# The mixer's first weight multiplied in three float32r passes, its low parts written by GpSimd

## The chip, the cores and the metric

One core of a Trainium2 chip runs the whole program. The metric is the device time of one execution in microseconds. One execution is also recorded by the hardware profiler; the trace gives each instruction's start and duration in microseconds from the span's start, by engine: PE is TensorE, PEld its weight loads, DVE is VectorE, ACT is ScalarE, POOL is GpSimd, SP the engine that issues the transfers.

## The reference, cut to what matters

256 tokens of width 1024 pass a first block (two layers) and a second block (two layers), all in float32. The change touches the mixer of each layer of the first block, above all `proj`:

```python
mod = c_act @ w_ada[l] + b_ada[l]
h = modulate(rms_norm(x, mixer_norm_g[l]), sh1, sc1)
proj = h @ w_in[l]                       # 256 x 1024 times 1024 x 3584
u_conv = proj[..., :2 * D_CONV]          # 1024 columns: value and gate of the conv branch
u_pool = proj[..., 2 * D_CONV:2 * D_CONV + D_POOL]
gate_a, gate_b = jnp.split(jax.nn.sigmoid(proj[..., 2 * D_CONV + D_POOL:]), N_BRANCHES, axis=-1)
y_a = conformer_conv_branch(u_conv, ...) # gated product, depthwise conv of 31 taps, layer norm, silu, matmul
y_b = pool_branch(u_pool, ...)           # window means of 2, 4, 8, 16 tokens, less the token; matmul
mixed = gate_a * y_a + gate_b * y_b
x = x + g1[:, None, :] * (mixed @ w_out[l])
```

## The kernel before

Activations are kept transposed: feature on the 128 partitions, 256 tokens along the free axis, so a tensor of width 1024 is 8 slices (`k`) of 128x256. TensorE multiplies a 128x128 weight block by a slice of 256 columns.

Weights pass through `ring`, four slots of 24 KB per partition. SP issues their transfers in a fixed order of units; a slot is loaded again once it has been released. In a mixer layer the units are: 3, 6, 7, 10, 11 for `w_in` (`WIN_1`; three groups of 256 output columns each, the last one two), 4, 5, 8, 9, 12 for `w_ada` (768 columns each), 14 for the two branches' output weights, 15 and 18 for `w_out`, and 13, 16, 17 for the next layer's `w_ada`.

The order of work on each engine is written out by hand; semaphores (`S.h`, `S.proj`, `S.ev` and so on) tie the engines together, and each engine takes its instructions in order. In the in-projection of one layer:

- TensorE runs 14 groups `i` of two 128-column halves, each half 8 products in float32 (`project`, L703; the first half is written out at L1133). Group `i` uses PSUM bank `i % 4`. It waits before group 4 for the first gated product, before group 6 for the second, and before others for ScalarE's evictions. Between groups it sums adaLN units (L720). Behind group 11 it sums the convolutions for the layer norm (L1151), one product as each convolution ends, and behind group 12 the squares (L1157). Behind group 13 it waits for the window means (`S.pooled`).
- ScalarE adds the shift to the normalized slices (L1571), then evicts the groups: sigmoid for the conv gates (L1696), a copy for the pool branch (L1701), sigmoids for the two branch gates (L1706).
- VectorE normalizes (L2082), multiplies adaLN units 4 and 5 by the condition (L2030 once and L2033 seven times a unit, 128x768), then for each pair of conv channels blocks a gated product (`glu`, L2157) and two convolutions: `conv(c)` is one L2163 and 30 dependent multiply-adds L2167 over 128x256. Then come the layer norm (L2185, L2189, L2191), with adaLN units between, and the branches' joins (L2195, L2204, L2212).
- GpSimd waits for the pool branch's evictions (`S.ev` of 4), then makes the window sums (L2860 to L2869, 11.45 us), and later adds the two gated branches (L2873).

The second block already splits weights this way: ScalarE rounds a piece of 128x1024 to float32r (L1583), VectorE subtracts it from the weight for the low part (L2088), and TensorE makes three passes, high by high, high by low, low by high.

Of the kernel before, what the change touches and what calls it, by code (L numbers as in the profile page):

```python
# [105 lines left out]
def mix_pieces():  # L106
# [32 lines left out]
         "upad pooled yb_t yb ya_t ya mix o_t xm").split()  # L139
# [14 lines left out]
def build(nc, a, out, scratch):  # L154
    with ExitStack() as ctx:
# [15 lines left out]
        act = sb("act", [P, 2, 2, T])  # L171
        bias = sb("bias", [P, NH, T])
# [92 lines left out]
        ring_lo = nc.alloc_sbuf_tensor_at("ring_lo", [P, RING, BUF], F32R, offset=ring_at)  # L265

# [430 lines left out]
        def _(pe):  # L697
# [399 lines left out]
            for l in range(L):  # L1097
# [13 lines left out]
                for i in range(14):  # L1111
                    u, g = divmod(i, 3)
                    unit = WIN_1[u]
                    if g != 1:
                        wait_landed(pe, 0, l, unit, parts=(g // 2,))
                    if i == 13:

                        wait_landed(pe, 0, l, unit, parts=(1,))
# [10 lines left out]
                    for c in range(2):  # L1129
                        if i == 0 and c == 0:  # L1130
                            for k in range(KD):
                                pe.wait_ge(S.h, k + 1)
                                mm(ps[:, 0, 0:T], w3(unit)[:, 0, k, 0:P], hk(k), start=(k == 0), stop=(k == KD - 1))  # L1133
                        else:
                            last = project(ps[:, i % 4, c * T:(c + 1) * T],
                                           lambda k: w3(unit)[:, g, k, c * P:(c + 1) * P], hk)
                            if l and i == 1 and c == 0:
                                last.then_inc(in_e, 1)
                    last.then_inc(S.proj, 1)
# [399 lines left out]
        def _(eng):  # L1539
# [18 lines left out]

            tables = itertools.count()
# [119 lines left out]
            for l in range(L):  # L1679
# [13 lines left out]
                shift(0, 0, 3)  # L1693
                for pair in range(2):
                    eng.wait_ge(S.proj, 2 + 2 * pair)
                    act_(sg[:, 2 * pair:2 * pair + 2, :], ps[:, 1 + 2 * pair, :].rearrange("p (c t) -> p c t", c=2),  # L1696
                         ACT.Sigmoid).then_inc(S.ev, 1)
                for pair in range(2):
# [3 lines left out]
                         ACT.Identity).then_inc(S.ev, 1)  # L1702
                for i in range(6, 14):
# [3 lines left out]
                         ACT.Sigmoid).then_inc(S.ev, 1)  # L1707
                    if i == 11:
# [304 lines left out]
        def _(eng):  # L2013
# [123 lines left out]
            for l in range(L):  # L2137
# [12 lines left out]
                if l:  # L2150
                    eng.drain().then_inc(in_e, 1)
                v_.memset(vpad[:, :, 0:PAD], 0.0)
# [674 lines left out]
        def _(eng):  # L2827
# [18 lines left out]
            for l in range(L):  # L2846
# [6 lines left out]
                own(g_.memset(w2[:, :, 0:UPAD], 0.0))  # L2853
# [92 lines left out]
```

## Time and profile before

| | |
|---|---|
| Time, median of 3 runs | 2038.87 us (2038.61 to 2039.55) |
| Profiled execution | 2038.24 us, span 2036.2 us |
| TensorE busy | 1951.9 us (96%), 12075 matmuls |
| VectorE busy | 1284.8 us (63%) |
| ScalarE busy | 726.5 us (36%) |
| GpSimd busy | 70.3 us (3%) |
| TensorE's granted clock, mean | 0.975 |
| In-projection, layer 0 | about 42 to 160 us |
| In-projection, layer 1 | about 504 to 614 us |

The shares are means over the whole span. The change is inside the two in-projections, so what it is worth has to be read there.

### The profile page before, as it was taken

The page shows a single profiled execution, that of the slowest core. Times are in us where ns is not written, and L with a number is a line of the kernel's source. Part 1 is how long each engine was busy: PE and PEld are TensorE (multiplying, and loading weights), DVE is VectorE, ACT ScalarE, POOL GpSimd, SP SyncE. Part 2 cuts the span into 40 slices and gives each one's busy share as a digit, 9 for nine tenths or more (in the row PEclk, how much of TensorE's full clock was granted, in tenths as well). Part 3 has the DMA queues.
Part 4 walks back from the last instruction along what each step waited for, and adds up shares of the span by engine and source line. Part 5 has one row for each costly group of instructions (what it writes and reads, how often), then busy time and mean ns, then how long its engine had stood idle before and what let it go on. Part 6 is the DMA issues. An engine that isn't in the chain of part 4 may idle for free.

```text
span 2036.2 us, 30613 instructions
## 1 busy us (share of the span) xinstructions
PE 1951.9 (96%) x12075; PEld 1575.9 (77%) x12075; DVE 1284.8 (63%) x2016; ACT 726.5 (36%) x1230; POOL 70.3 (3%) x111
## 2 busy tenths in 40 slices
PE   7999899998999899998999999999999999999998
PEld 7878644554888645555999888899989998888997
DVE  5899433335999423435788757666668887575555
ACT  2011222223021222224433556544463436555444
POOL 0101000000101000000000002000000000210000
PEclk7999799999999799999999999999999999999999
DMA  8939799996948799998599842667638995526651
GB/s 313 375 114 330 311 390 411 406 413 246 341 132 321 304 413 402 416 410 313 201 330 347 271 125 83 229 237 259 214 125 296 327 346 145 145 72 206 200 186 41
DMA packets 266961, 547.04 MB, mean 269 GB/s; under 512 B 31042, under 2 KB 187212, under 8 KB 242252
## 3 DMA queue, kind: packets, MB, share of 16 engines
q1 hardware_dynamic: 266828, 545.19, 73.9%
q8 instruction: 92, 1.51, 0.3%
q14 instruction: 41, 0.34, 0.0%
HBM read 544.08 MB, written 4.22 MB: 269 GB/s over the span
## 4 chain that ended last, share of the span: by engine, by line
PE 72%; DVE 15%; issue 4%; ACT 4%; SPq 2%; DMA 2%; POOL 0%; DVEq 0%; ACTq 0%; POOLq 0%
PE ps L837 11%; PE ps L761 10%; PE ps L703 9%; PE ps L734 6%; PE ps L736 6%; PE ps L735 6%; PE ps L922 6%; DVE acc L2033 5%; PE ps L789 3%; DVE arena L2167 3%; DVE wsp L2088 2%; PE ps L906 2%; PE ps L720 2%; SPq L438 2%; ACT wsp L1583 1%
## 5 line engine op out<-in xcount | busy, mean ns | idle before, releaser
L2088 DVE TENSOR_TENSOR wsp<-ring,wsp 128x1024 fp32r<-128x1024 f32 x264 | 321.6, 1224 | 185.7 <-ACT wsp L1583 178.7
L734 PE MATMUL ps<-hsp,wsp 128*128 128x256 f32 x1408 | 401.1, 285 | 5.1 <-DVE hsp L2565 3.1
L735 PE MATMUL ps<-hsp,wsp 128*128 128x256 f32 x1408 | 398.4, 283 | 0.0
L736 PE MATMUL ps<-hsp,wsp 128*128 128x256 f32 x1408 | 398.3, 283 | 0.0
L1583 ACT ACTIVATE wsp<-ring 128x1024 fp32r<-128x1024 f32 x264 | 278.1, 1057 | 334.6 <-PE ps L736 244.3
L703 PE MATMUL ps<-arena,ring 128*128 128x256 f32 x1280 | 287.8, 386 | 6.2 <-PE ps L703 2.8
L703 PEld LDWEIGHTS ps<-arena,ring 128*128 128x128 f32 x1280 | 246.4, 194 | 42.7 <-issue 5.0
L734 PEld LDWEIGHTS ps<-hsp,wsp 128*128 128x128 f32 x1408 | 270.0, 192 | 8.1 <-issue 3.7
L735 PEld LDWEIGHTS ps<-hsp,wsp 128*128 128x128 f32 x1408 | 270.2, 192 | 0.7
L736 PEld LDWEIGHTS ps<-hsp,wsp 128*128 128x128 f32 x1408 | 270.1, 192 | 0.0
L761 PE MATMUL ps<-wsp,asp 128*128 128x512 f32 x1056 | 255.0, 394 | 1.7 <-DVE wsp L2088 0.2
L837 PE MATMUL ps<-ring,hpick 128*64 128x512 f32 x1024 | 231.2, 605 | 7.4 <-issue 7.4
L761 PEld LDWEIGHTS ps<-wsp,asp 128*128 128x128 f32 x1056 | 194.2, 188 | 49.3 <-DVE wsp L2088 9.7
L2033 DVE SCALAR_TENSOR_TENSOR acc<-ring,cvec,acc 128x768 f32<-128x768 f32 x196 | 199.6, 1018 | 10.2 <-DVE wsp L2088 3.6
L837 PEld LDWEIGHTS ps<-ring,hpick 128*64 128x64 f32 x1024 | 75.0, 140 | 156.0 <-issue 156.0
L2424 DVE TENSOR_REDUCE rt<-ps 64x1 f32<-64x2 f32 x64 | 10.1, 158 | 205.4 <-PE ps L864 204.4
L2361 DVE SCALAR_TENSOR_TENSOR x<-ps,mod,x 128x256 f32<-128x256 f32 x256 | 106.6, 478 | 49.6 <-PE ps L907 48.0
L2167 DVE SCALAR_TENSOR_TENSOR arena<-arena,vec 128x256 f32<-128x256 f32 x240 | 127.2, 530 | 8.6
L922 PE MATMUL ps<-ring,turned_e 128*64 128x512 f32 x512 | 116.9, 598 | 0.0
L1640 ACT ACTIVATE silu_e<-ps 128x256 f32<-128x256 f32 x32 | 12.3, 383 | 216.2 <-PE ps L837 216.2
L2415 DVE TENSOR_TENSOR y_low<-ps,y_high 128x512 fp32r<-128x512 f32 x64 | 44.3, 692 | 70.5 <-ACT y_high L1633 70.5
L922 PEld LDWEIGHTS ps<-ring,turned_e 128*64 128x64 f32 x512 | 33.9, 136 | 60.1 <-issue 59.9
(260 smaller groups left out, 2547.1 us busy)
## 6 DMA issues: line engine op xcount, KB each, us to landing
ring<-in_w_expert_gate_dram SPq DMA_DIRECT2D x64, 1024.0 KB, 8.9
ring<-in_w_expert_up_dram SPq DMA_DIRECT2D x64, 1024.0 KB, 11.0
ring<-in_w_expert_down_dram SPq DMA_DIRECT2D x64, 1024.0 KB, 10.3
ring<-in_ada_w_dram SPq DMA_DIRECT2D x48, 1152.0 KB, 9.1
ring<-in_ffn_w_gate_dram SPq DMA_DIRECT2D x44, 1024.0 KB, 11.8
ring<-in_ffn_w_up_dram SPq DMA_DIRECT2D x44, 1024.0 KB, 14.2
ring<-in_ffn_w_down_dram SPq DMA_DIRECT2D x44, 1024.0 KB, 5.1
ring<-in_w_ada_dram SPq DMA_DIRECT2D x32, 1152.0 KB, 11.4
```

The costliest lines, as they stand in the source:

```text
L703: last = mm(dst, wk(k), rhs(k), start=(k == 0), stop=(k == n - 1))
L734: mm(dst, hi, v_hi, start=start, stop=False, skip_group_check=True)
L735: mm(dst, hi, v_lo, start=False, stop=False, skip_group_check=True)
L736: return mm(dst, lo, v_hi, start=False, stop=stop, skip_group_check=True)
L761: last = mm(yps(hf, dh), tok, w[:, wide_cols(dh)], start=start, stop=(final and c == 1 and tok is t_lo), skip_group_check=True)
L837: last = mm(ps[halves(t), i % 2, :], hpick[:, m % 2, k, i % 2 * P + CAP * t:i % 2 * P + CAP * (t + 1)], w3(unit)[:, 0:2, k, :], start=(k = ...
L922: last = mm(ps[halves(t), 4 + dh, :], turned_e[:, i % 2, c, halves(t)], wdown(unit)[:, c, wide_cols(dh)], start=(c == 0), stop=(c == 1))
L1583: act_(split_part(at % SPLITS, 0, n), piece(unit, n), ACT.Identity).then_inc(S.whi, 1)
L2033: last = v_.scalar_tensor_tensor(acc[:, slot, :], w[:, k, :], cond[:, k:k + 1], acc[:, slot, :], ALU.mult, ALU.add)
L2088: v_.tensor_tensor(split_part(at % SPLITS, 1, n), piece(unit, n), split_part(at % SPLITS, 0, n, F32), ALU.subtract).then_inc(S.wlo, 1)
L2167: last = v_.scalar_tensor_tensor(cv[:, c, :], vpad[:, c, j:j + T], vB[:, j * KC + c:j * KC + c + 1], cv[:, c, :], ALU.mult, ALU.add)
L2361: last = v_.scalar_tensor_tensor(x[:, k, :], ps[:, bank, c * T:(c + 1) * T], mod[:, 40 + k:41 + k], x[:, k, :], ALU.mult, ALU.add)
```

## The change

Each of the two layers' in-projections (the 14 groups above) goes from one float32 product to three float32r passes. A piece is 128x1024 of a `w_in` group: four k slices of 256 columns, 28 pieces a layer. For each piece ScalarE writes the rounded high part into one of five buffers (`in_high`), GpSimd subtracts it from the weight and writes the rounded low part over the weight in the ring (`ring_lo`, the same addresses), and TensorE runs 24 passes of 256 columns. The five high buffers lie in `bias` and `silu`, and ScalarE waits for TensorE to have used piece p - 5. ScalarE rounds the tokens' slices as well, each right behind its shift, and VectorE subtracts for their low part (8 instructions of 128x256, between `normalize` and the adaLN units). TensorE no longer waits for the transfers; ScalarE does. GpSimd's 28 subtractions stand ahead of its wait for the pool branch, so its window sums come behind them. In layer 1 ScalarE rounds pieces 0 and 1 ahead of the shift.

```diff
--- before.py
+++ after.py
@@ -136,7 +136,7 @@
 SMALL_1, SMALL_2 = 4, 5
 
 MIXER = ("vec_t ada_acc ada_sum ada_mod ada_part sq sum std rstd hn h proj ev v conv ln1 lnc lnq ln2 lnd lnz lns "
-         "upad pooled yb_t yb ya_t ya mix o_t xm").split()
+         "upad pooled yb_t yb ya_t ya mix o_t xm hhi hlo mhi mlo mused").split()
 EXPERTS = ("log_t log lexp ht_t hth htl sel rank route gsel gath_t gath gathl cs_t cs_m cs upd dnd sil act at_t at "
            "selt_t selt yh yl sc_t xs xd wrank wsel wgt_t wgt wgath_t wgath wcs yg").split()
 SECOND = ("vec_t ada_acc ada_sum ada_mod ada_part hn h hl whi wlo wused sil act prod ph yq ysq sd px xsd dx xT "
@@ -169,6 +169,7 @@
         silu = sb("silu", [P, 2, 2, T])
         silu_at = nc.sbuf_base - 4 * 4 * T
         act = sb("act", [P, 2, 2, T])
+        bias_at = nc.sbuf_base
         bias = sb("bias", [P, NH, T])
         bias_rows = bias[:].rearrange("p h t -> p (h t)")[0:NH, 0:384]
         acc = sb("acc", [P, 2, COLS])
@@ -263,6 +264,21 @@
 
 
         ring_lo = nc.alloc_sbuf_tensor_at("ring_lo", [P, RING, BUF], F32R, offset=ring_at)
+        in_hi = nc.alloc_sbuf_tensor_at("in_hi", [P, 3, PIECE], F32R, offset=bias_at + 4 * PIECE)
+        in_hi_2 = nc.alloc_sbuf_tensor_at("in_hi_2", [P, 2, PIECE], F32R, offset=silu_at)
+        mix_h_hi = nc.alloc_sbuf_tensor_at("mix_h_hi", [P, KD, T], F32R, offset=arena_at + 4 * (ARENA + KD * T))
+        mix_h_lo = nc.alloc_sbuf_tensor_at("mix_h_lo", [P, KD, T], F32R, offset=arena_at + 4 * ARENA)
+        HIGH_IN, PIECES_IN = 5, 28
+
+        def in_piece(v, p):
+
+            u, g = divmod(p // 2, 3)
+            at = g * KD * 256 + p % 2 * PIECE
+            return v[:, WIN_1[u] % RING, at:at + PIECE]
+
+        def in_high(p):
+            n = p % HIGH_IN
+            return in_hi[:, n, :] if n < 3 else in_hi_2[:, n - 3, :]
 
         xt = x[:].rearrange("p k t -> p (k t)").rearrange("p (h d) -> p h d", h=TH)
         diag = std[:, 0:TH * P].rearrange("p (h n) -> p h n", h=TH)
@@ -1111,11 +1127,6 @@
                 for i in range(14):
                     u, g = divmod(i, 3)
                     unit = WIN_1[u]
-                    if g != 1:
-                        wait_landed(pe, 0, l, unit, parts=(g // 2,))
-                    if i == 13:
-
-                        wait_landed(pe, 0, l, unit, parts=(1,))
                     if i == 4:
                         pe.wait_ge(S.v, 1)
                     elif i == 5:
@@ -1126,17 +1137,24 @@
                         pe.wait_ge(S.ev, 2)
                     elif i >= 8:
                         pe.wait_ge(S.ev, i - 5)
-                    for c in range(2):
-                        if i == 0 and c == 0:
-                            for k in range(KD):
-                                pe.wait_ge(S.h, k + 1)
-                                mm(ps[:, 0, 0:T], w3(unit)[:, 0, k, 0:P], hk(k), start=(k == 0), stop=(k == KD - 1))
-                        else:
-                            last = project(ps[:, i % 4, c * T:(c + 1) * T],
-                                           lambda k: w3(unit)[:, g, k, c * P:(c + 1) * P], hk)
-                            if l and i == 1 and c == 0:
-                                last.then_inc(in_e, 1)
-                    last.then_inc(S.proj, 1)
+                    for half in range(2):
+                        p = 2 * i + half
+                        pe.wait_ge(S.mlo, p + 1)
+                        for n in range(4):
+                            k = 4 * half + n
+                            if i == 0:
+                                pe.wait_ge(S.hlo, k + 1)
+                            for c in range(2):
+                                dst, at = ps[:, i % 4, c * T:(c + 1) * T], n * 256 + c * P
+                                w_hi, w_lo = in_high(p)[:, at:at + P], in_piece(ring_lo, p)[:, at:at + P]
+                                mm(dst, w_hi, mix_h_hi[:, k, :], start=(k == 0 and c == 0), stop=False,
+                                   skip_group_check=True)
+                                mm(dst, w_hi, mix_h_lo[:, k, :], start=False, stop=False, skip_group_check=True)
+                                last = mm(dst, w_lo, mix_h_hi[:, k, :], start=False, stop=(k == KD - 1),
+                                          skip_group_check=True)
+                                if l and i == 1 and k == 6 and c == 0:
+                                    last.then_inc(in_e, 1)
+                        last.then_inc(S.proj if half else S.mused, 1)
                     if g == 2 or i == 13:
                         pe.wait_ge(S.proj, i + 1)
                         release(pe, unit)
@@ -1556,6 +1574,23 @@
                 eng.wait_ge(S.sum, n + 1)
                 act_(std[:, 0:T], ps[:, bank, 0:T], ACT.Sqrt, bias=eps[:, 0:1], scale=1.0 / D).then_inc(S.std, 1)
 
+            def in_high_part(l, p):
+
+                u, g = divmod(p // 2, 3)
+                landed_part = 1 if g == 2 or p == PIECES_IN - 1 else 0
+                if p % 2 == 0 or p == PIECES_IN - 1:
+                    wait_landed(eng, 0, l, WIN_1[u], parts=(landed_part,))
+                q = p - HIGH_IN
+                if q >= 0:
+                    eng.wait_ge(S.proj if q % 2 else S.mused, q // 2 + 1)
+                act_(in_high(p), in_piece(ring, p), ACT.Identity).then_inc(S.mhi, 1)
+
+            def in_highs(l, done):
+
+                for p in (2 * done + HIGH_IN - 2, 2 * done + HIGH_IN - 1):
+                    if p < PIECES_IN:
+                        in_high_part(l, p)
+
             tables = itertools.count()
 
             def table(kind):
@@ -1690,21 +1725,37 @@
                 if l:
                     eng.drain().then_inc(in_e, 1)
                 table(ACT.Sigmoid)
-                shift(0, 0, 3)
+                if l:
+                    in_high_part(l, 0)
+                    in_high_part(l, 1)
+                eng.wait_ge(S.ada_mod, units_in(2))
+                for k in range(KD):
+                    eng.wait_ge(S.hn, k + 1)
+                    act_(h[:, k, :], h[:, k, :], ACT.Identity, bias=mod[:, k:k + 1]).then_inc(S.h, 1)
+                    eng.wait_ge(S.h, k + 1)
+                    act_(mix_h_hi[:, k, :], h[:, k, :], ACT.Identity).then_inc(S.hhi, 1)
+                for p in range(2 if l else 0, HIGH_IN):
+                    in_high_part(l, p)
+                in_highs(l, 1)
                 for pair in range(2):
                     eng.wait_ge(S.proj, 2 + 2 * pair)
                     act_(sg[:, 2 * pair:2 * pair + 2, :], ps[:, 1 + 2 * pair, :].rearrange("p (c t) -> p c t", c=2),
                          ACT.Sigmoid).then_inc(S.ev, 1)
+                    in_highs(l, 2 + 2 * pair)
+                    if pair == 0:
+                        in_highs(l, 3)
                 for pair in range(2):
                     eng.wait_ge(S.proj, 5 + pair)
                     eng.wait_ge(S.upad, 1)
                     act_(upad[:, 2 * pair:2 * pair + 2, UPAD:], ps[:, pair, :].rearrange("p (c t) -> p c t", c=2),
                          ACT.Identity).then_inc(S.ev, 1)
+                    in_highs(l, 5 + pair)
                 for i in range(6, 14):
                     eng.wait_ge(S.proj, i + 1)
                     gate, j = (ga, i - 6) if i < 10 else (gb, i - 10)
                     act_(gate[:, 2 * j:2 * j + 2, :], ps[:, i % 4, :].rearrange("p (c t) -> p c t", c=2),
                          ACT.Sigmoid).then_inc(S.ev, 1)
+                    in_highs(l, i + 1)
                     if i == 11:
 
                         for c in range(KC):
@@ -2149,6 +2200,10 @@
                 normalize(0)
                 if l:
                     eng.drain().then_inc(in_e, 1)
+                for k in range(KD):
+                    eng.wait_ge(S.hhi, k + 1)
+                    v_.tensor_tensor(mix_h_lo[:, k, :], h[:, k, :], mix_h_hi[:, k, :].bitcast(F32), ALU.subtract
+                                     ).then_inc(S.hlo, 1)
                 v_.memset(vpad[:, :, 0:PAD], 0.0)
                 v_.tensor_copy(cnext[:], cvec[:, 0:KD] if l < L - 1 else cvec[:, KD:2 * KD])
 
@@ -2851,6 +2906,10 @@
                 eng.wait_ge(S.upad, 1)
                 own(g_.memset(w1[:, :, 0:UPAD], 0.0))
                 own(g_.memset(w2[:, :, 0:UPAD], 0.0))
+                for p in range(PIECES_IN):
+                    eng.wait_ge(S.mhi, p + 1)
+                    g_.tensor_tensor(in_piece(ring_lo, p), in_piece(ring, p), in_high(p).bitcast(F32), ALU.subtract
+                                     ).then_inc(S.mlo, 1)
                 eng.wait_ge(S.ev, 4)
 
                 src = upad
```

## Rows read from the trace of the kernel before

**Rows 1.** Chain of waits, layer 0, 60 to 150 us: start, duration, engine, line.
```profile
138.72 0.50 DVE arena L2167
...
141.87 1.10 PE ps L1151 x2
```

**Rows 2.** VectorE in order of time, layer 0: start, duration, instruction, idle before.
```profile
52.93 0.62 DVE L2030 TENSOR_SCALAR acc<-ring,cvec 128x768 f32<-128x768 f32 x1 [7.73 <-DMA ring<-in_w_ada_dram]
...
61.64 0.62 DVE L2030 TENSOR_SCALAR acc<-ring,cvec 128x768 f32<-128x768 f32 x1 [0.63 <-DMA ring<-in_w_ada_dram]
...
71.13 15.59 DVE L2167 SCALAR_TENSOR_TENSOR arena<-arena,vec 128x256 f32<-128x256 f32 x30
...
87.80 21.97 DVE L2167 SCALAR_TENSOR_TENSOR arena<-arena,vec 128x256 f32<-128x256 f32 x30
...
153.61 1.75 DVE L2189 RECIPROCAL std<-std 128x256 f32<-128x256 f32 x1 [1.21 <-ACT std L1716]
```

**Rows 3.** TensorE in order of time, layer 0 (96 records are 48 products).
```profile
115.54 20.96 PE L703 MATMUL ps<-arena,ring 128*128 128x256 f32 x96 [0.45 <-PE ps L703]
...
141.87 1.10 PE L1151 MATMUL ps<-arena,ones 128*128 128x256 f32 x2 [3.53 <-DVE arena L2167]
```

**Rows 4.** Chain of waits, layer 1, at the layer-norm sums.
```profile
596.06 1.98 PE ps L1151 x8
```

**Rows 5.** TensorE in order of time: two float32r passes behind each other.
```profile
282.23 0.28 PE L906 MATMUL ps<-eturn,y_high 128*128 128x256 f32 x1
282.35 0.28 PE L907 MATMUL ps<-eturn,y_low 128*128 128x256 f32 x1
```

**Rows 6.** GpSimd in order of time: the subtraction of 128x1024, layer 0.
```profile
103.44 2.41 POOL L2869 TENSOR_TENSOR arena<-arena 128x1024 f32<-128x1024 f32 x1
```

**Rows 7.** Chain of waits, layer 0, beside GpSimd's work.
```profile
94.57 2.11 DVE arena L2167
...
103.66 2.48 DVE arena L2167
```

**Rows 8.** Multiply-adds of L2167 in two stretches: us, VectorE busy (instructions), clock.
```profile
94.40:105.85 11.45, 11.10 (x11) 1.00 0.96 318
111.00:122.45 11.45, 10.66 (x23) 1.00 0.53 174
```

**Rows 9.** The convolution's first instruction: count, ns minimum/median/maximum.
```profile
L2163 DVE TENSOR_SCALAR arena<-arena,vec x8: 402/411/2297, 70.7 to 580.8; 128x256 f32<-128x256 f32 x8
```

**Rows 10.** VectorE by shape: a float32 write and an fp32r write of 128x512.
```profile
L2102 DVE TENSOR_TENSOR asp<-silu,asp 128x512 fp32r<-128x512 f32 x44 | 30.1, 685 | 0.0
...
L2157 DVE TENSOR_TENSOR arena<-arena,ps 128x512 f32<-128x512 f32 x4 | 2.7, 684 | 0.5 <-DVE acc L2033 0.5
```

**Rows 11.** ScalarE by shape: rounded weights, h, rounded tokens.
```profile
L1583 ACT ACTIVATE wsp<-ring 128x1024 fp32r<-128x1024 f32 x264 | 278.1, 1057 | 334.6 <-PE ps L736 244.3 <-PE ps L761 47.5 <-DMA ring<-in_ffn_w_up_dram 42.4
...
L1571 ACT ACTIVATE arena<-arena,mod 128x256 f32<-128x256 f32 x32 | 13.2, 495 | 27.6 <-DVE arena L2082 27.6
...
L1820 ACT ACTIVATE hsp<-arena 128x256 fp32r<-128x256 f32 x16 | 6.3, 422 | 0.1
```

**Rows 12.** ScalarE in order of time: h of layer 0, a table's first use in layer 1.
```profile
42.37 3.30 ACT L1571 ACTIVATE arena<-arena,mod 128x256 f32<-128x256 f32 x8 [24.77 <-DVE arena L2082]
...
503.26 0.20 ACT L1564 ACTIVATE none<-eps 128x1 f32<-128x1 f32 x1
```

**Rows 13.** VectorE in order of time, layer 1.
```profile
503.76 3.26 DVE L2082 SCALAR_TENSOR_TENSOR arena<-x,gs,std 128x256 f32<-128x256 f32 x8
...
507.88 0.62 DVE L2030 TENSOR_SCALAR acc<-ring,cvec 128x768 f32<-128x768 f32 x1 [0.49 <-DMA ring<-in_w_ada_dram]
...
516.78 0.62 DVE L2030 TENSOR_SCALAR acc<-ring,cvec 128x768 f32<-128x768 f32 x1 [0.84 <-DMA ring<-in_w_ada_dram]
...
581.27 15.59 DVE L2167 SCALAR_TENSOR_TENSOR arena<-arena,vec 128x256 f32<-128x256 f32 x30
```

**Rows 14.** TensorE by stretch: us, busy (records), granted clock, DMA.
```profile
141.80:146.00 4.20, 4.13 (x11) 0.59 0.91 321
```

## Prediction

> **What bounds the kernel now.** The change lives in the in-projection of each of the two mixer layers, so I read that stage. First the chain of waits over 40 to 160 us (layer 0) [rows 1]: behind a weight transfer it enters VectorE and stays there, multiply-add after multiply-add of the depthwise convolution (L2167, 0.50 us each), until TensorE takes over at 141.87. Then VectorE in order of time [rows 2]: it waits 7.7 us for a transfer, and from 52.93 on it is busy without a gap worth the name, with two adaLN units of eight instructions and four convolutions of 31 (the first 30 multiply-adds stand there; the third and fourth take 15.59 us like them). Of waits the rows note 0.63 us for a transfer and, well behind the convolutions, 1.21. TensorE in order of time says the same from the other side [rows 3]: its matmuls of groups 0 to 11 are done at 136.5, and it then sits idle for 3.53 us until the last convolution is there. In layer 1 the two engines end together: TensorE comes to the layer-norm sums at 596.06 and runs them through in 1.98 us [rows 4], of which the last quarter needs the fourth convolution, over at 596.9 [rows 13]. So the stage is a tie that VectorE wins by a hair. A shorter TensorE gives nothing here, and each microsecond added to VectorE is paid in full.
>
> **What TensorE saves.** A float32 product of 128x128 by 256 columns is two records: 96 records took 20.96 us [rows 3], 0.218 each, 0.437 a product. A float32r pass over 256 columns starts every 0.12 us [rows 5], so three are 0.36. Per layer 14x2x8 = 224 products: 97.8 us before, 672 x 0.12 = 80.6 after, 17 us less per layer. By the paragraph above at most 0.8 us of it (layer 1) is on the path, and only if VectorE moved up, which nothing here makes it do.
>
> **What GpSimd's 28 pieces cost.** Each piece is a subtraction of 128x1024, and the trace holds one of just that operation and size: L2869, 2.41 us [rows 6]. What matters is what VectorE does meanwhile. The convolution's multiply-adds run at 0.50 us in the chain, but the one that meets L2869 takes 2.48 us, and the one that meets the first 128x1084 addition of L2860 takes 2.11 [rows 7]. In the 11.45 us of GpSimd's work VectorE finishes 11 multiply-adds, in 11.45 us without it 23 [rows 8]. So an instruction of VectorE stands still until GpSimd's is through; then one runs, then GpSimd's next. The whole convolution that meets this work takes 21.97 us against 15.59 for each of the others [rows 2]. The convolution's first instruction, with one input, is caught too (2297 ns at most, median 411 [rows 9]). Nearly all of VectorE's work from 52.93 to the end of the convolutions is of the kinds that stand still: the adaLN multiply-adds and the convolutions read two SBUF tensors. The exceptions are the two gated products (one operand in PSUM, 0.7 us each), too short to matter.
>
> Price of a piece, h: 2.48 - 0.50 = 1.98 us. Lower bound: scaled from the addition, (2.11 - 0.50) x 1024/1084 = 1.52. Upper bound: the whole of L2869's 2.41. I take 1.98, the row of the same operation and size. That the piece is written as fp32r is not in any GpSimd row; on VectorE such a write costs the same as a plain one (685 against 684 ns for 128x512 [rows 10]), so I add nothing.
>
> The Trainium skill (GPSIMD Engine Reference, 2.1 Instruction dispatch, with the clock of its section 1) puts a two-input GpSimd loop at no less than about 2.5 cycles per element at 1.2 GHz. An estimate from that page is 2.13 us a piece, a little over the row's 1.98; the sum below would then end at about 2156 instead of 2148.
>
> **Layer 0.** ScalarE now makes, per token slice, h and then its rounded copy, the second waiting for the first: 0.50 + 0.42 = 0.92 us, eight of them 7.4 [rows 11], from 42.4 to 49.7 (before: 45.7 [rows 12]). VectorE's eight low halves of the tokens follow within that and 0.4 us more, and are hidden by its wait until 52.93. The first high part (1.06 us [rows 11]) is there at 50.8, so GpSimd's piece 0 runs 50.8 to 52.8, while VectorE waits: free. The other 27 fall in VectorE's busy time: ScalarE keeps five pieces ahead of TensorE, TensorE stops at group 6 for the second gated product (behind the first convolution), by when pieces 0 to 16 may be done, and the last 11 follow at TensorE's 24 x 0.12 = 2.9 us each in the convolutions after. None can slip behind the last one. 27 x 1.98 = 53.5, less the wait of 0.63 that vanishes: +52.9. The convolutions end at 194 instead of 141.9.
>
> **Layer 1.** Here pieces 0 and 1 are rounded ahead of h, so GpSimd takes them just as VectorE normalizes (503.76 to 507.0 [rows 13]). Two holds, 4.0 us, put its last slice at 511. ScalarE is free of its table's first use at 503.5 [rows 12] and of the two pieces at 505.6; eight pairs of 0.92 would end at 513.0, and the slices that come late make it about 513.8. The last low half is 0.4 later, and with the small instructions behind it the first adaLN unit starts at about 514.9 instead of 507.88 [rows 13]: +7.0, two holds included. 26 more pieces: 51.5. The wait of 0.84 [rows 13] vanishes, and TensorE was 0.8 us the later one here: 7.0 + 51.5 - 0.84 - 0.8 = +56.9.
>
> **What I cost at nothing.** ScalarE gains 28 x 1.06 + 8 x 0.42 = 33 us a layer; it waits for TensorE most of the stage, and TensorE now waits for VectorE; uncovered, it would be those 33. GpSimd's window sums (11.45 us [rows 8]) stand behind the 28 pieces, and TensorE waits for them after group 13. The first convolution ends near 118 (86.7 [rows 2] and 16 holds), the 28th piece is through 33 us later, near 151 (11 pieces at 2.9), the sums near 163, covered by the convolutions up to 194; uncovered they cost 11.5. They hold VectorE as before, so nothing changes there. No DMA is added; ring slots are freed by TensorE, later than before in groups 0 to 6 but ahead of the convolutions' end. ScalarE now waits for unit 6 to land before it evicts the first gate; the gated product needs that only behind two adaLN units that are themselves late. Behind the convolutions VectorE is the path again: the third adaLN unit starts at once and ends 9.5 us later. Group 12 is 1.2 us shorter, which can take the 1.21 us wait [rows 2] of layer 0. Against that TensorE will have been idle for tens of us: after only 3.5 us idle it was granted 0.59 of its clock for the next 4.2 us [rows 14]. I let these two cancel; at the lower level throughout, group 12 would take 11.5 us, and the overshoot would be some 5 us a layer.
>
> **Sum.** 52.9 + 56.9 = 110 us on the profiled execution's 2038.24 us (span 2036.2, 2.0 around it; the median of the three runs is 2038.87): 2148. In terms of the price: 55 h + 0.8 (27 holds and -0.6 in layer 0; 28 holds, 3.0 of the start that are not holds, -0.8 and -0.8 in layer 1).
>
> **Rivals.**
> 1. The forecast: holds of about 1.98 us add up on VectorE. 2148; 2123 with h = 1.52, 2172 with h = 2.41. Chance 0.86.
> 2. Not slower: GpSimd's subtractions do not hold VectorE (the rounded output, or operands in place, go another way than L2869). The convolutions then end where they did. Layer 0 gains the 1.2 us wait, layer 1 loses 3.0 at its start, less 0.8 of waiting and 0.8 of tie: 2038.24 - 1.2 + 1.4 = 2038. It decides from h = 0.06 down (4.1 us, 0.2% of the time, less 0.8, over 55). Against it stand the two rows of 7 and the halved count of 8. Chance 0.03. By the Trainium skill (SBUF — State Buffer, Who interferes with whom) a GpSimd instruction that reads SBUF and a VectorE one with two SBUF inputs take turns whole, the later one blocked; by that rule this rival can't be, and the trace agrees (2.48 against 0.50 us).
> 3. Faster: TensorE is the true bound and VectorE has room; both layers would give 17 us, 2004. The 3.53 us of idle TensorE in layer 0 speak against it. Chance 0.02.
> 4. A piece is much dearer than L2869, as a rounded write from GpSimd is unmeasured: at 3 us, 55 x 3 + 0.8 = 166, 2204. Nothing speaks for it but the lack of a row. Chance 0.08. The last 0.01 is for something unseen.
>
> Of the unknown costs, h alone gives 2123 to 2172; three pieces more or fewer that meet an idle VectorE are 6 us, the low clock up to 10. Range 2114 to 2180. A measurement of this kernel tells 0.2%, 4.1 us, from no change. Slower 0.95, same 0.03, faster 0.02.
>
> **What would show it.** The 56 subtractions at 2.0 to 3.1 us each on GpSimd; the median multiply-add of the convolution still near 0.5 but many at 2.4 to 2.5; four convolutions that together take about 105 us instead of 69; TensorE idle for tens of us ahead of the layer-norm sums; layer 0's last sum near 194 and layer 1's some 110 us later than 596. It would be wrong if the long multiply-adds are few, if GpSimd's pieces run late and fall behind the convolutions, or if a piece takes much over 2.4 us.

## The result, and the profile after

The changed kernel takes 2151.36 us (median of four runs, 2150.36 to 2153.43) against 2038.88 of the kernel before (four runs, 2038.61 to 2039.55): a ratio of 1.0554, with a 95% interval of 1.0539 to 1.0568. Its profiled execution took 2150.64 us with a span of 2148.6, 112.4 us more than the one of before. The prediction was 2148.

The profile's first part is the place to begin: TensorE lost 15 us of busy time (1951.9 before), GpSimd gained 148 (70.3), and VectorE, which got only 16 small instructions more, gained 116 (1284.8).

```profile
PE 1936.5 (90%) x12523; PEld 1585.0 (74%) x12523; DVE 1400.5 (65%) x2032; ACT 786.5 (37%) x1302; POOL 218.4 (10%) x167
...
L2222 DVE SCALAR_TENSOR_TENSOR arena<-arena,vec 128x256 f32<-128x256 f32 x240 | 192.6, 803 | 8.6
...
L2911 POOL TENSOR_TENSOR ring_lo<-ring,in_hi 128x1024 fp32r<-128x1024 f32 x56 | 148.0, 2668 | 82.4 <-ACT in_hi L1586 82.4
```

The two groups of instructions under it (mean ns behind the busy time) say where: the convolution's multiply-adds, L2222 (L2167 before), average 803 ns where one takes 0.50 us in the chain of [rows 1], and the 56 subtractions of GpSimd, L2911, are new.

The chain of waits of the changed kernel shows one multiply-add after another (start, duration); it answers to [rows 7].

```profile
105.51 0.50 DVE arena L2222
...
106.03 2.70 DVE arena L2222
...
108.75 2.50 DVE arena L2222
...
111.27 0.49 DVE arena L2222
```

GpSimd in order of time gives the reason for the change of pace at 106.03: its next two pieces start then. After a second long wait the last eleven follow from 128.06 on; the last piece ends at 159.9 and the window sums begin.

```profile
106.03 4.93 POOL L2911 TENSOR_TENSOR ring_lo<-ring,in_hi 128x1024 fp32r<-128x1024 f32 x2 [13.69 <-ACT in_hi L1586]
...
128.06 5.09 POOL L2911 TENSOR_TENSOR ring_lo<-ring,in_hi 128x1024 fp32r<-128x1024 f32 x2 [11.47 <-ACT in_hi L1586]
...
157.54 2.34 POOL L2911 TENSOR_TENSOR ring_lo<-ring,in_hi 128x1024 fp32r<-128x1024 f32 x1 [0.83 <-ACT in_hi L1586]
159.84 5.95 POOL L2919 TENSOR_TENSOR arena<-arena 128x1084 f32<-128x1084 f32 x4
```

The table by stretches, in the same two lengths as [rows 8], counts VectorE's instructions (us, busy and count, TensorE's granted clock): 23 in 11.45 us without GpSimd, 8 beside its pieces.

```profile
94.40:105.85 11.45, 10.66 (x23) 0.69 0.75 275
105.99:117.44 11.45, 11.20 (x8) 0.90 0.54 174
```

VectorE in order of time shows what that makes of the stage: four convolutions in layer 0, the normalization and the start of the first adaLN unit in layer 1, and the last convolution there.

```profile
94.57 23.87 DVE L2222 SCALAR_TENSOR_TENSOR arena<-arena,vec 128x256 f32<-128x256 f32 x30
...
119.52 31.93 DVE L2222 SCALAR_TENSOR_TENSOR arena<-arena,vec 128x256 f32<-128x256 f32 x30
...
151.96 28.08 DVE L2222 SCALAR_TENSOR_TENSOR arena<-arena,vec 128x256 f32<-128x256 f32 x30
...
180.40 15.59 DVE L2222 SCALAR_TENSOR_TENSOR arena<-arena,vec 128x256 f32<-128x256 f32 x30
...
560.80 7.43 DVE L2133 SCALAR_TENSOR_TENSOR arena<-x,gs,std 128x256 f32<-128x256 f32 x8
...
571.20 0.62 DVE L2081 TENSOR_SCALAR acc<-ring,cvec 128x768 f32<-128x768 f32 x1
...
695.68 15.59 DVE L2222 SCALAR_TENSOR_TENSOR arena<-arena,vec 128x256 f32<-128x256 f32 x30
```

Only the last convolution of each layer, with GpSimd through, takes the 15.59 us of [rows 2]. TensorE in order of time has its last layer-norm sums of layer 0 at 196.04 instead of 141.87 [rows 3]: 54.2 us later. It stood idle for 22.8 and 14.7 us ahead of the last two pairs.

```profile
180.10 1.22 PE L1169 MATMUL ps<-arena,ones 128*128 128x256 f32 x2 [22.81 <-DVE arena L2222]
196.04 1.22 PE L1169 MATMUL ps<-arena,ones 128*128 128x256 f32 x2 [14.72 <-DVE arena L2222]
```

In layer 1 the normalization starts 57.0 us late (560.80 against 503.76 [rows 13]) and the last convolution ends at 711.27 instead of 596.86 (581.27 + 15.59 [rows 13]): 114.4 us late, 57.4 of them from this layer.

### The profile page after: what moved, and what is told of

The parts are those of the page before. It is cut to its first block, busy times and chain, and to the rows that moved or that the text cites. A ratio compares the mean times of both kernels' runs of the same rounds, so it can differ in the third digit from the quotient of the medians.

```text
span 2148.6 us, 31685 instructions
## 1 busy us (share of the span) xinstructions
PE 1936.5 (90%) x12523; PEld 1585.0 (74%) x12523; DVE 1400.5 (65%) x2032; ACT 786.5 (37%) x1302; POOL 218.4 (10%) x167
## 4 chain that ended last, share of the span: by engine, by line
PE 65%; DVE 24%; issue 4%; ACT 4%; SPq 2%; DMA 1%; POOL 0%; DVEq 0%; ACTq 0%; POOLq 0%
PE ps L853 10%; DVE arena L2222 9%; PE ps L777 9%; DVE acc L2084 7%; PE ps L750 6%; PE ps L752 5%; PE ps L751 5%; PE ps L938 5%; PE ps L719 4%; PE ps L805 3%; DVE wsp L2139 2%; PE ps L922 2%; SPq L454 1%; PE ps L736 1%; PE ps L923 1%
## 5 line engine op out<-in xcount | busy, mean ns | idle before, releaser
L2084 DVE SCALAR_TENSOR_TENSOR acc<-ring,cvec,acc 128x768 f32<-128x768 f32 x196 | 237.4, 1211 | 10.2 <-DVE wsp L2139 3.6
L2222 DVE SCALAR_TENSOR_TENSOR arena<-arena,vec 128x256 f32<-128x256 f32 x240 | 192.6, 803 | 8.6
L1150 PE MATMUL ps<-mix_h_hi,in_hi 128*128 128x256 f32 x448 | 137.1, 306 | 46.0 <-DVE arena L2212 23.2
L2911 POOL TENSOR_TENSOR ring_lo<-ring,in_hi 128x1024 fp32r<-128x1024 f32 x56 | 148.0, 2668 | 82.4 <-ACT in_hi L1586 82.4
L2960 POOL TENSOR_TENSOR arena<-arena,stat 128x512 f32<-128x512 f32 (+1 forms) x32 | 34.0, 1081 | 1139.0 <-DVE stat L2788 1139.0
L1152 PE MATMUL ps<-mix_h_lo,in_hi 128*128 128x256 f32 x448 | 134.2, 300 | 0.0
L1153 PE MATMUL ps<-mix_h_hi,ring_lo 128*128 128x256 f32 x448 | 133.6, 298 | 0.0
L1150 PEld LDWEIGHTS ps<-mix_h_hi,in_hi 128*128 128x128 f32 x448 | 94.3, 210 | 47.5 <-DVE arena L2212 23.6
```

The source lines that it names most:

```text
L1150: mm(dst, w_hi, mix_h_hi[:, k, :], start=(k == 0 and c == 0), stop=False, skip_group_check=True)
L1152: mm(dst, w_hi, mix_h_lo[:, k, :], start=False, stop=False, skip_group_check=True)
L2084: last = v_.scalar_tensor_tensor(acc[:, slot, :], w[:, k, :], cond[:, k:k + 1], acc[:, slot, :], ALU.mult, ALU.add)
L2222: last = v_.scalar_tensor_tensor(cv[:, c, :], vpad[:, c, j:j + T], vB[:, j * KC + c:j * KC + c + 1], cv[:, c, :], ALU.mult, ALU.add)
L2911: g_.tensor_tensor(in_piece(ring_lo, p), in_piece(ring, p), in_high(p).bitcast(F32), ALU.subtract).then_inc(S.mlo, 1)
```

## The experiments

Theory A is the prediction's: each subtraction of GpSimd makes VectorE stand still, for about 2 us. Theory B: the rest of the change (ScalarE's new work, the order, the waits) is what slows the stage. Theory C, once A stood against B: VectorE is slowed by GpSimd's traffic in SBUF whatever its own operands are, against A in the sharper form that it is held because its *second* operand in SBUF is. The runs of the kernel before beside the ten had medians of 2037.87 to 2039.0.

**GpSimd's subtraction taken out.** The rest of the change stays; the low parts of the weight are left out, and the third pass reads the high part again.

```diff
-  w_hi, w_lo = in_high(p)[:, at:at + P], in_piece(ring_lo, p)[:, at:at + P]
+  w_hi = w_lo = in_high(p)[:, at:at + P]
...
-  g_.tensor_tensor(in_piece(ring_lo, p), in_piece(ring, p), in_high(p).bitcast(F32), ALU.subtract
-                   ).then_inc(S.mlo, 1)
+  g_.memset(in_piece(ring_lo, p)[:, 0:1].bitcast(F32), 0.0).then_inc(S.mlo, 1)
```

> The changed kernel, but GpSimd's 28 subtractions a layer become memsets of one column, with the same waits and signals, and TensorE's third pass reads the high part once more; the low parts of the weight are left out of the computation. Theory A (GpSimd's subtraction makes VectorE stand still, about 2 us a piece): the convolutions end where they did before the change, layer 0 gains the wait of 1.2 us behind them and layer 1 loses about 3 us at its start: 2036 to 2043 us. Theory B (VectorE is slowed by the rest of the change: ScalarE's rounding, three passes reading SBUF, the waits behind pieces): nearly all of the loss stays, 2130 to 2151 us.

Measured: 2046.61 us (2045.81 to 2047.34), 1.0041 [1.0027, 1.0055]. B falls: 104.7 us of the 112.5 go with the subtraction alone. A's figure was too low by 4 us. VectorE in order of time shows why:

```profile
73.11 15.59 DVE L2222 SCALAR_TENSOR_TENSOR arena<-arena,vec 128x256 f32<-128x256 f32 x30
...
121.82 21.94 DVE L2222 SCALAR_TENSOR_TENSOR arena<-arena,vec 128x256 f32<-128x256 f32 x30
...
507.12 3.25 DVE L2133 SCALAR_TENSOR_TENSOR arena<-x,gs,std 128x256 f32<-128x256 f32 x8
```

The convolutions run at their old 15.59; the 21.94 of one convolution beside the window sums has moved from the second [rows 2] to the fourth. What is left is outside the holds: the first gated product waited 2.28 us for ScalarE, and in layer 1 the first adaLN unit started 8.9 us after the normalization (516.01), where before it was 4.1 [rows 13], since the tokens' low parts wait for ScalarE's pairs.

**Half of each subtraction.** GpSimd works on 512 of a piece's 1024 columns; the third pass reads the high part, as above.

```diff
...
+  g_.tensor_tensor(in_piece(ring_lo, p)[:, 0:512], in_piece(ring, p)[:, 0:512],
+                   in_high(p)[:, 0:512].bitcast(F32), ALU.subtract).then_inc(S.mlo, 1)
```

> The same, but each subtraction keeps 512 of its 1024 columns (and TensorE's third pass reads the high part, so the low parts are left out). Theory A: the price of a piece is GpSimd's time on it. 512 columns took 1.26 us in GpSimd's sums of the kernel before, so a hold of 1.0 to 1.25 us, 55 of them and 0.8: 2094 to 2108 us. Theory B: 2130 to 2151 us.

Measured: 2092.85 us (two runs, 2090.53 and 2095.16), 1.0269 [1.0246, 1.0293]; just under A's range and far from B's.

```profile
L2911 POOL TENSOR_TENSOR ring_lo<-ring,in_hi 128x512 fp32r<-128x512 f32 x56 | 83.9, 1520 | 110.3 <-ACT in_hi L1586 110.3
```

Over the run without subtraction it costs 46.2 us, the whole one 104.7: by 55 held pieces 0.84 and 1.90 us. The time grows with the length of GpSimd's instruction.

**The kernel before, with idle subtractions.** 28 subtractions a layer of `x` from `x`'s other half into a spare buffer, which nobody waits for; the results are not used.

```diff
...
+  for p in range(28):
+      if p % 3 == 0:
+          own.wait()
+      own(g_.tensor_tensor(spare[:, p % 3, :], x_flat[:, 0:PIECE], x_flat[:, PIECE:2 * PIECE], ALU.subtract))
```

> The kernel before, with 28 subtractions of 128x1024 a layer added on GpSimd from the start of the normalization on. They read two halves of x and write a spare buffer that nobody reads, and nobody but GpSimd's own window sums waits for them. Theory A: all 28 stand in VectorE's way. In layer 0 some 8 meet the normalization, push it past the wait until 52.93 by about 9 us, and 20 cost 1.98 each; in layer 1 all 28 cost 1.98: 2130 to 2146 us. Theory B: GpSimd's work costs VectorE nothing, 2038 to 2043 us.

Measured: 2138.09 us (2137.54 and 2138.64), 1.0491 [1.0470, 1.0512], in A's range. Nothing of the change but the subtractions is in this kernel, and it loses 99 us. VectorE in order of time:

```profile
42.05 13.70 DVE L2085 SCALAR_TENSOR_TENSOR arena<-x,gs,std 128x256 f32<-128x256 f32 x8
...
58.55 21.11 DVE L2036 SCALAR_TENSOR_TENSOR acc<-ring,cvec,acc 128x768 f32<-128x768 f32 x7
...
105.79 33.74 DVE L2170 SCALAR_TENSOR_TENSOR arena<-arena,vec 128x256 f32<-128x256 f32 x30
...
140.62 15.59 DVE L2170 SCALAR_TENSOR_TENSOR arena<-arena,vec 128x256 f32<-128x256 f32 x30
```

Here GpSimd starts at once, so that the normalization (3.26 in [rows 13]), both adaLN units (7.42 without GpSimd) and the first convolution are held, and nothing behind them.

**VectorE subtracts.** The 28 subtractions go to VectorE, between the adaLN units and, from the ninth, after every third tap of the convolutions.

```diff
...
+  def in_low(p):
+      eng.wait_ge(S.mhi, p + 1)
+      v_.tensor_tensor(in_piece(ring_lo, p), in_piece(ring, p), in_high(p).bitcast(F32), ALU.subtract
+                       ).then_inc(S.mlo, 1)
...
-  for p in range(PIECES_IN):
-      eng.wait_ge(S.mhi, p + 1)
-      g_.tensor_tensor(in_piece(ring_lo, p), in_piece(ring, p), in_high(p).bitcast(F32), ALU.subtract
-                       ).then_inc(S.mlo, 1)
```

> The changed kernel with the 28 subtractions of a layer done by VectorE itself, spread between its adaLN units and the taps of the convolutions; GpSimd does none. The same subtraction takes VectorE 1.22 us in the second block. Theory A: VectorE pays 1.25 us a piece instead of 1.98, two pieces of layer 0 hidden in its wait: 32.5 and about 36 us, 2102 to 2112 us, faster than the changed kernel with less help. Theory B: the rest of the change costs what it did and VectorE's work comes on top, 2200 us or more.

Measured: 2101.74 us (2096.62 to 2101.96), 1.0313 [1.0296, 1.0331], just under A's range. VectorE in order of time, a piece between taps:

```profile
78.75 1.22 DVE L2234 TENSOR_TENSOR ring_lo<-ring,in_hi 128x1024 fp32r<-128x1024 f32 x1
79.89 1.52 DVE L2223 SCALAR_TENSOR_TENSOR arena<-arena,vec 128x256 f32<-128x256 f32 x3
81.33 1.22 DVE L2234 TENSOR_TENSOR ring_lo<-ring,in_hi 128x1024 fp32r<-128x1024 f32 x1
```

From one piece to the next are 2.58 us, of which three taps take 1.56 (0.52 each): a piece costs VectorE 1.0 us when it does the work itself, and about 2.0 when GpSimd does it. The "off-loaded" subtraction is dearer for VectorE than its own.

**The convolution's running sum in PSUM.** On top of the change the multiply-adds of a convolution take and leave their sum in a free stretch of PSUM, so that only one operand and no result is in SBUF; the last tap writes SBUF.

```diff
+  part = ps[:, 7, T:2 * T]
...
-  last = v_.scalar_tensor_tensor(cv[:, c, :], vpad[:, c, j:j + T],
-                                 vB[:, j * KC + c:j * KC + c + 1], cv[:, c, :],
+  last = v_.scalar_tensor_tensor(cv[:, c, :] if j == TAPS - 1 else part, vpad[:, c, j:j + T],
+                                 vB[:, j * KC + c:j * KC + c + 1], part,
                                  ALU.mult, ALU.add)
```

> The changed kernel, but the convolutions' running sum lies in PSUM (half of bank 7) and only the last tap writes SBUF, so that a multiply-add reads one SBUF tensor instead of two. GpSimd's pieces are as they were. Theory A, in the form that the second SBUF operand is what is held: no multiply-add of the convolutions stands still any more, not for pieces and not for the window sums (6.4 us a layer before). The holds in the adaLN units remain, 23 us in layer 0 and 18 and the late start in layer 1: 2066 to 2082 us. Theory C: GpSimd's traffic slows VectorE whatever its operands are: 2145 to 2160 us, no change.

Measured: 2078.03 us (2075.93 to 2080.83), 1.0193 [1.0178, 1.0209]: A holds, C falls. VectorE and then GpSimd in order of time:

```profile
53.91 17.48 DVE L2084 SCALAR_TENSOR_TENSOR acc<-ring,cvec,acc 128x768 f32<-128x768 f32 x7
...
95.09 15.19 DVE L2225 SCALAR_TENSOR_TENSOR ps<-arena,vec,ps 128x256 f32<-128x256 f32 x29
...
112.02 15.19 DVE L2225 SCALAR_TENSOR_TENSOR ps<-arena,vec,ps 128x256 f32<-128x256 f32 x29
```

```profile
105.58 4.75 POOL L2914 TENSOR_TENSOR ring_lo<-ring,in_hi 128x1024 fp32r<-128x1024 f32 x2 [13.91 <-ACT in_hi L1586]
111.33 4.77 POOL L2914 TENSOR_TENSOR ring_lo<-ring,in_hi 128x1024 fp32r<-128x1024 f32 x2 [1.00 <-ACT in_hi L1586]
```

GpSimd runs its pieces at 105.58 and 111.33 as before, and the 29 multiply-adds beside them take 15.19 us, the pace of an undisturbed one; the adaLN units, whose sums are still in SBUF, are held as before (17.48 where 7.42 is undisturbed).

The edit takes two things of a multiply-add out of SBUF, the second operand and the result. The last tap of a convolution parts them: it takes its sum from PSUM and writes SBUF. Beside a piece it takes 0.48 us too, so the operand is what is held and not the result.

```profile
143.58 0.48 DVE L2225 SCALAR_TENSOR_TENSOR arena<-arena,vec,ps 128x256 f32<-128x256 f32 x1
```

```profile
142.85 4.75 POOL L2914 TENSOR_TENSOR ring_lo<-ring,in_hi 128x1024 fp32r<-128x1024 f32 x2 [0.99 <-ACT in_hi L1586]
```

**The adaLN units in PSUM too.** The running sums of the two adaLN units ahead of the convolutions go to PSUM as well.

```diff
...
-  last = v_.scalar_tensor_tensor(acc[:, slot, :], w[:, k, :], cond[:, k:k + 1], acc[:, slot, :], ALU.mult, ALU.add)
+  last = v_.scalar_tensor_tensor(whole if k == KD - 1 else part, w[:, k], cond[:, k:k + 1], part, ALU.mult, ALU.add)
```

> As the run before, and the running sums of the two adaLN units ahead of the convolutions lie in PSUM too (banks 6 and 7). Theory A: only the normalization of layer 1 and VectorE's eight low parts can still be held. Against the run without subtractions (2046.6) the window sums' 6.4 us a layer go as well, and layer 1 starts about 1.5 us later: 2031 to 2041 us, about the kernel before. Theory C: 2145 to 2160 us.

Measured: 2045.64 us (2038.51 to 2045.89), 1.0026 [1.0012, 1.0040]. 105.7 of the 112.5 us are back with all of the change's arithmetic in place, but A's figure was too low by 5 us. In its trace the adaLN unit behind the convolutions, still in SBUF, now meets the window sums (9.61 us instead of 7.42), and in layer 1 the first adaLN unit starts 10.4 us after the normalization, whose eight instructions take 7.44, held by the two early pieces.

**The kernel before with the convolution in PSUM**, and nothing else changed.

> The kernel before, with only the convolutions' running sum in PSUM. Theory A: the window sums no longer hold the second convolution (21.97 us should be near 16). In layer 0 TensorE's groups end at 136.5, so some 4 us are to be had there; in layer 1 TensorE is the later one already, and nothing is: 2033 to 2037 us. Theory C: 2038 to 2040 us, no change.

Measured: 2032.96 us (seven runs, 2031.46 to 2035.01), 0.9970 [0.9958, 0.9981]: 0.3% faster than the kernel before, at the lower end of A's range. VectorE, then GpSimd, in order of time:

```profile
88.11 15.19 DVE L2170 SCALAR_TENSOR_TENSOR ps<-arena,vec,ps 128x256 f32<-128x256 f32 x29
```

```profile
95.50 5.58 POOL L2863 TENSOR_TENSOR arena<-arena 128x1084 f32<-128x1084 f32 x4 [52.58 <-ACT arena L1701]
```

The second convolution, 21.97 us in [rows 2] beside the window sums, takes the same as the others.

**Both in PSUM, and the start mended.** On top of the last but one: no early pieces in layer 1, the tokens' low parts on GpSimd, the first gate's eviction ahead of ScalarE's wait for a transfer.

```diff
-  if l:
-      in_high_part(l, 0)
-      in_high_part(l, 1)
...
-      v_.tensor_tensor(mix_h_lo[:, k, :], h[:, k, :], mix_h_hi[:, k, :].bitcast(F32), ALU.subtract)
...
+      g_.tensor_tensor(mix_h_lo[:, k, :], h[:, k, :], mix_h_hi[:, k, :].bitcast(F32), ALU.subtract)
```

> As the run with both sums in PSUM, and three changes of order: no piece is rounded ahead of h in layer 1, GpSimd subtracts the tokens' low parts instead of VectorE, and ScalarE evicts the first gate before it waits for unit 6. Theory A: VectorE then has less to do than in the kernel before and is not held, its convolutions end 6 us earlier in either layer, and TensorE's 17 us shorter groups are done by then: 2022 to 2032 us, below both kernels. Theory C: 2140 us or more.

Measured: 2041.60 us (eleven runs, 2037.41 to 2044.30), 1.0011 [1.0002, 1.0020]. The expectation failed by nearly 10 us. VectorE in order of time, layer 0 and then layer 1:

```profile
136.58 0.48 DVE L2226 SCALAR_TENSOR_TENSOR arena<-arena,vec,ps 128x256 f32<-128x256 f32 x1
...
140.35 9.91 DVE L2089 SCALAR_TENSOR_TENSOR acc<-ring,cvec,acc 128x768 f32<-128x768 f32 x7
...
597.09 10.13 DVE L2089 SCALAR_TENSOR_TENSOR acc<-ring,cvec,acc 128x768 f32<-128x768 f32 x7
...
638.12 0.88 DVE L2263 SCALAR_TENSOR_TENSOR arena<-ps,vec,arena 128x256 f32<-128x256 f32 x2 [2.58 <-PE ps L719]
```

The convolutions end 4.8 us ahead of before in layer 0 and 2.8 in layer 1. Then the next adaLN unit, in SBUF, meets the window sums and loses 2.5 and 2.7 us, and behind it, in layer 1, VectorE waits for TensorE (1.99 and 2.58 us, against one wait of 1.30 before). The order costs VectorE a hold of its own as well: beside GpSimd's low parts of the tokens the normalization takes 4.67 and 4.66 us instead of 3.26. TensorE by stretches in layer 1 (us, busy, granted clock: 1.00 is the upper of its two levels, 0.50 the lower, and a mean lies between):

```profile
594.00:625.00 31.00, 26.44 (x156) 0.87 0.75 260
625.00:660.00 35.00, 33.86 (x155) 0.92 0.84 313
```

The kernel before has 1.00 and 0.94 in the stretches of the same work (596 to 625 and 625 to 656).

**The window sums moved back between the pieces.** Two kernels: the last one with GpSimd's window sums after its 14th piece, or after its 20th (`p == 20`). Rival D is that what is left is TensorE's.

```diff
   for p in range(PIECES_IN):
+      if p == 14:
+          eng.wait_ge(S.ev, 4)
...
       eng.wait_ge(S.mhi, p + 1)
```

> As the run before it (2041.6), but GpSimd makes its window sums after its 14th piece and no longer after its 28th, so that they fall into the convolutions, which have their running sums in PSUM and are not held. A: the third adaLN unit, which took 9.91 and 10.13 us beside the window sums, is back at 7.42 in both layers; 5 us go, 2034 to 2039. Rival D: what is left is TensorE's, which waits 5 us for the last convolution and then runs at the lower clock; the window sums only change places with other work: 2040 to 2046, and above 2042 if the 14 pieces behind them now come late for TensorE.

> The same with the window sums after the 20th piece. A: as after the 14th, 2034 to 2039, as long as they end before the last convolution. D: 2040 to 2046; if the pieces behind them come late for TensorE, more of it shows here than after the 14th, since fewer products are left to make up for it.

Measured: 2049.41 us (2043.32 to 2049.69), 1.0051 [1.0039, 1.0063], and 2044.35 (2041.92 to 2046.28), 1.0035 [1.0022, 1.0048]. A's times fall. The second lies in D's range; the first lies 3.4 us above it, on the side of D's clause about late pieces. VectorE, then TensorE, of the second kernel in order of time:

```profile
142.03 1.42 DVE L2244 SCALAR_TENSOR_TENSOR arena<-ps,arena 128x256 f32<-128x256 f32 x4 [5.32 <-PE ps L1169]
...
144.24 7.41 DVE L2089 SCALAR_TENSOR_TENSOR acc<-ring,cvec,acc 128x768 f32<-128x768 f32 x7
```

```profile
126.30 0.55 PE L1150 MATMUL ps<-mix_h_hi,in_hi 128*128 128x256 f32 x1 [6.79 <-POOL ring_lo L2936]
126.64 0.42 PE L1152 MATMUL ps<-mix_h_lo,in_hi 128*128 128x256 f32 x1
126.86 0.42 PE L1153 MATMUL ps<-mix_h_hi,ring_lo 128*128 128x256 f32 x1
```

The adaLN unit is back at 7.41, as A said. But TensorE waits 6.79 us for the pieces behind the window sums, and its passes then start 0.22 us apart instead of the 0.12 of [rows 5], at a granted clock of 0.50 from 126.3 to 128.5, the lower level. The convolutions are done at 136.7 and VectorE waits 5.32 us for the sums. That the late pieces should cost more after the 20th than after the 14th, as the expectation had it, was the wrong way round. In layer 0 TensorE's waits for pieces come to 18.5 and 18.6 us, against 11.8 with the window sums last, so they do not part the two; why the first is 5 us slower stays open.

## Why the prediction came out right

**What bounds the stage.** That VectorE sets both in-projections, and that TensorE's saving is therefore not on the path, holds: TensorE stood idle for 22.8 and 14.7 us ahead of its last sums of layer 0.

**The price of a piece.** From start to start the two held multiply-adds above take 2.72 and 2.52 us, an undisturbed one 0.52: 2.20 and 2.00 a piece, against 1.98 forecast. Against the run without subtraction the mean of the 55 held pieces is 104.7 / 55 = 1.90. By the Trainium skill (GPSIMD Engine Reference, 2.1 Instruction dispatch) the estimate was no less than 2.13 us for GpSimd's instruction; the trace agrees (2.67 us on average here, 2.41 with VectorE's sums in PSUM), but as the price to VectorE the figure was 0.23 too high in the mean. The bounds of 1.52 and 2.41 were wider than needed.

**Layer 0.** Forecast +52.9, measured +54.2. The first piece was free, as said; the four convolutions took 99.5 us (forecast about 105, 68.7 before), and the two adaLN units took more of the holds.

**Layer 1.** Within it forecast +56.9, and 57.7 up to the last convolution (the 0.8 of tie added), measured 57.4. The start was sized well in total and less well in its parts: the first adaLN unit stood 10.4 us behind the normalization's start instead of 4.1, 6.3 more where 7.0 was forecast. ScalarE's pairs came every 0.85 us, not 0.92.

**What was costed at nothing.** The window sums stayed covered, but with less margin than said: they started at 159.84, not at 151. The last eleven pieces came every 2.9 us, as forecast, but from 128.06 on and not from 118: TensorE had to run group 6 first (from 119.09), and only behind that group's eviction did ScalarE, at 126.94, round the next piece. The low clock after TensorE's idling was to cancel out; no row singles its cost out. Between the layers the delay grew from 54.2 to 57.0, with VectorE's wait for the router's products at 5.01 instead of 3.47 us and for the next norm's standard deviation at 3.80 instead of 2.54; behind layer 1 it fell from 114.4 to 112.4. Neither was in the sum, and that they nearly cancel is luck; why the delay fell stays open.

**The rivals.** Not slower: the price is 1.9 to 2.2 us, not under 0.06. Faster: refuted by TensorE's idle time. A dearer piece: L2911 took 2.67 us on average in this kernel, yet 2.41 with both of VectorE's sums in PSUM, as long as the plain subtraction of [rows 6] and 0.05 more than the 2.36 of that one in the kernel before with its convolution in PSUM: the 0.26 go with VectorE's operands, and the rounded write costs 0.05 us at most. Of the forecast's mechanism the runs sharpen one thing. It is the second operand in SBUF that gets a multiply-add held. One-operand instructions from SBUF to SBUF can be held too, as the prediction read from [rows 9]: the first of an adaLN unit took 2.37 us in the changed kernel instead of 0.62, and a copy of 128x8 beside the idle subtractions 2.18 instead of 0.11. In the run with the convolution's sum in PSUM its first instruction, whose result then is in PSUM, took 0.55 us beside the pieces and without them.

```profile
593.52 2.37 DVE L2081 TENSOR_SCALAR acc<-ring,cvec 128x768 f32<-128x768 f32 x1 [0.25 <-DVE acc L2084]
```

By the Trainium skill (SBUF — State Buffer, Who interferes with whom) a VectorE instruction with at most one SBUF input does not contend with GpSimd, unless it runs in a 2-port performance mode. The trace agrees for the multiply-adds (15.19 us for 29 of them beside GpSimd's pieces); the mode of the held one-operand instructions stands in no trace here.

**What stays.** With the holds gone, three passes still bring nothing: 2041.60 us at best, 8.6 more than the kernel before with its convolution in PSUM alone. What the runs show is that GpSimd's order is then full: window sums behind the pieces hold an adaLN unit, window sums between them make TensorE wait. That the lower clock behind those waits makes up the rest is read from the stretches, and no run isolates it.

## What to carry to other kernels

Before work is moved to an idle GpSimd, look at what VectorE does in that stretch: if its instructions have two operands in SBUF, most of GpSimd's time is VectorE's time too (1.9 of 2.67 us a piece here), and VectorE would have done the same subtraction in about half of what it lost by standing still. Where VectorE keeps a running sum, putting the sum into a free stretch of PSUM takes it out of GpSimd's way at next to no cost (0.49 us a multiply-add either way, 0.14 more for the first instruction of a convolution), and this alone was worth 6 us to the kernel before. When such a hold is removed, look at once for what is late next: it was GpSimd's own order, then TensorE.

## What had not been expected of the hardware

- A multiply-add that keeps its sum in PSUM takes as long as one in SBUF: 15.19 us for 29 of 128x256 against 15.59 for 30 (0.52 each), and 6.39 us for six of 128x768 against 7.42 for seven (1.06 each). Only the first instruction of a sum, with one operand, grew: from 0.41 to 0.55 us and from 0.62 to 1.02.
- The hold goes both ways: GpSimd's piece took 2405 ns on average where both sums of VectorE were in PSUM and 2668 beside VectorE's two-operand instructions; its 128x16 products of the window sums took 0.92 us instead of 0.22 while they met the adaLN unit.
- VectorE does the same subtraction, 128x1024 with a rounded result, in 1.0 us between taps and 1.16 one behind the other (four in 4.63 us), less than half of GpSimd's 2.4.
